# Adjacent feature blocks, modulation chunks of 2 by 1024 columns, and routing weights of places by rounded products with two columns

## The edit

Block `k` now holds the 128 adjacent features `128 k` to `128 k + 127`, with the weights repacked on the way in. A modulation chunk holds 2 of the 8 feature blocks for all 1024 columns of one modulation row, so that a row takes four chunks, products have 256 columns in place of 64, and rows are stored with runs of 256 values. The products for the places' weights take `sel` and `extra` as rounded float32 (one pass), with the weights as a pair of columns, rounded value and rest, which VectorE adds afterwards. The repacking of `w_in`, `w_router`, `moe_gate_up`, `moe_down` and `b_mod` follows the same layouts and is left out below.

```diff
-MOD_CHUNKS = 6 * D // 256
+MOD_PARTS = 4
+MOD_COLS = D // 4
+MOD_CHUNKS = 6 * MOD_PARTS
...
+    dw_pairs = nc.alloc_sbuf_tensor_at("dw_pairs", [P, TT, EPG + OCTS, 2], F32R, offset=region_v_at + 4 * (1536 + LG_AT + 4))
...
-        return mod_dram[l, c:c + 1, i0 * D:(i0 + n) * D].rearrange("a (b j n) -> a b j n", j=4, n=64)
+        return mod_dram[l, c:c + 1, i0 * D:(i0 + n) * D].rearrange("a (r j n) -> a r j n", j=4, n=MOD_COLS)
...
-                w = loaded("mod", g, c).rearrange("p (k n) -> p k n", k=K8)
-                for k in range(K8):
+                w = loaded("mod", g, c).rearrange("p (k n) -> p k n", k=2)
+                row, part = c // MOD_PARTS * MOD_COLS, c % MOD_PARTS
+                for k in range(2):
                     for j in range(4):
-                        mm = pe.matmul(ps[MOD_BANK[g]][32 * j:32 * j + 32, c * 64:c * 64 + 64], cT[:, k, :],
-                                       w[:, k, j * 64:j * 64 + 64], start=(k == 0), stop=(k == K8 - 1),
+                        mm = pe.matmul(ps[MOD_BANK[g]][32 * j:32 * j + 32, row:row + MOD_COLS], cT[:, 2 * part + k, :],
+                                       w[:, k, j * MOD_COLS:(j + 1) * MOD_COLS], start=(part == 0 and k == 0), stop=(part == MOD_PARTS - 1 and k == 1),
                                        tile_position=(0, 32 * j), skip_group_check=True)
...
-                    mm = pe.transpose(ps[banks[k]][:, t * P:(t + 1) * P], h[:, t, k:D:K8], ident)
+                    mm = pe.transpose(ps[banks[k]][:, t * P:(t + 1) * P], h[:, t, k * P:(k + 1) * P], ident)
...
-                        mm = pe.transpose(ps[2 * t + half][:, k * P:(k + 1) * P], h[:, t, 4 * half + k:D:K8], ident)
+                        mm = pe.transpose(ps[2 * t + half][:, k * P:(k + 1) * P], h[:, t, (4 * half + k) * P:(4 * half + k + 1) * P], ident)
...
-                        mm = pe.matmul(ps[gather_bank(o, k)][:, 0:TOK], src[:, t, k:D:K8], sel[:, t, :, :].rearrange("p v n -> p (v n)"),
+                        mm = pe.matmul(ps[gather_bank(o, k)][:, 0:TOK], src[:, t, k * P:(k + 1) * P], sel[:, t, :, :].rearrange("p v n -> p (v n)"),
                                        start=(t == 0 and i == 0), stop=(t == TT - 1 and i == 1))
...
-                out = ps[3 if o else 7][:, TOK + v:TOK + v + 1]
+                out = ps[3 if o else 7][:, TOK + 2 * v:TOK + 2 * v + 2]
...
-                    mm = pe.matmul(out, sel[:, t, v, :].bitcast(F32), dw8[:, t, q:q + 1], start=(t == 0), stop=(t == TT - 1 and v < 2))
+                    mm = pe.matmul(out, sel[:, t, v, :], dw_pairs[:, t, q, :], start=(t == 0), stop=(t == TT - 1 and v < 2))
                 if v == 2:
                     for t in range(TT):
-                        mm = pe.matmul(out, extra[:, t, :].bitcast(F32), dif[:, t, o:o + 1], start=False, stop=(t == TT - 1))
+                        mm = pe.matmul(out, extra[:, t, :], dw_pairs[:, t, EPG + o, :], start=False, stop=(t == TT - 1))
...
-                        mm = pe.transpose(ps[4 + v // 2][:, at_:at_ + P], hd[:, v, k:FF:2], ident)
+                        mm = pe.transpose(ps[4 + v // 2][:, at_:at_ + P], hd[:, v, k * P:(k + 1) * P], ident)
...
-                dve.tensor_copy(rt[:, COL_AT + VISITS * (o % 2):COL_AT + VISITS * (o % 2 + 1)], ps[3 if o else 7][:, TOK:TOK + VISITS])\
+                pairs = ps[3 if o else 7][:, TOK:TOK + 2 * VISITS].rearrange("p (v n) -> p v n", n=2)
+                dve.tensor_reduce(rt[:, COL_AT + VISITS * (o % 2):COL_AT + VISITS * (o % 2 + 1)], pairs, AX.X, ALU.add)\
                     .then_inc(e["w_col"], 1)
...
-            dve.tensor_tensor(col3(DIF_AT, OCTS), dw8[:, :, 0:OCTS], dw8[:, :, OCTS:EPG], ALU.subtract).then_inc(s["tgt"], 1)
+            link(dve.tensor_tensor(col3(DIF_AT, OCTS), dw8[:, :, 0:OCTS], dw8[:, :, OCTS:EPG], ALU.subtract))
+            for values, q, n in ((dw8, 0, EPG), (col3(DIF_AT, OCTS), EPG, OCTS)):
+                link(dve.tensor_copy(dw_pairs[:, :, q:q + n, 0], values))
+                last = dve.tensor_tensor(dw_pairs[:, :, q:q + n, 1], values, dw_pairs[:, :, q:q + n, 0].bitcast(F32), ALU.subtract)
+            last.then_inc(s["tgt"], 1)
...
-        w_mod=np.asarray(w["w_mod"]).reshape(DEPTH, P, K8, MOD_CHUNKS, 256).transpose(0, 3, 1, 2, 4).reshape(DEPTH, MOD_CHUNKS, P, -1),
+        w_mod=np.asarray(w["w_mod"]).reshape(DEPTH, P, MOD_PARTS, 2, 6, D).transpose(0, 4, 2, 1, 3, 5).reshape(DEPTH, MOD_CHUNKS, P, -1),
```

More of the change, by code:

```diff
@@ L380, in store_group @@
         for c in range(2):
-            dst = mod_rows(g // 3, c, g % 3 * 2, 2).rearrange("a b j n -> (a j) b n")
+            dst = mod_rows(g // 3, c, g % 3 * 2, 2).rearrange("a r j n -> (a j) r n")
             src = mod_sums[c:P:32, g * 512:(g + 1) * 512]
-            engine.dma_start(dst, src.rearrange("p (b n) -> p b n", n=64)).then_inc(s[done], 16)
+            engine.dma_start(dst, src.rearrange("p (r n) -> p r n", n=MOD_COLS)).then_inc(s[done], 16)
     def norms(l, which, i=TT):
@@ L958, in _ @@
             chosen = rt[:, M_AT:M_AT + TT * EXPERTS].rearrange("p (t n) -> p t n", t=TT)
-            dw8 = rt[:, DW_AT:DW_AT + TT * EPG].rearrange("p (t n) -> p t n", t=TT)
-            dif = rt[:, DIF_AT:DIF_AT + TT * OCTS].rearrange("p (t n) -> p t n", t=TT)
             counts = ps[7][:, 0:(TT + 1) * EXPERTS].rearrange("p (t n) -> p t n", t=TT + 1)
@@ L1188, in _ @@
                             for i, src in enumerate((h_hi_again, h_lo)):
-                                mm = pe.matmul(ps[3][:, 0:2 * P], src[:, t, k:D:K8], sel[:, t, 0:2, :].rearrange("p b n -> p (b n)"),
+                                mm = pe.matmul(ps[3][:, 0:2 * P], src[:, t, k * P:(k + 1) * P], sel[:, t, 0:2, :].rearrange("p b n -> p (b n)"),
                                                start=(t == 0 and i == 0), stop=(t == TT - 1 and i == 1))
@@ L1222, in _ @@
                             at_ = (2 * b + k) * P
-                            mm = pe.transpose(ps[2][:, at_:at_ + P], hd[:, b, k:FF:2], ident)
+                            mm = pe.transpose(ps[2][:, at_:at_ + P], hd[:, b, k * P:(k + 1) * P], ident)
                     mm.then_inc(r["multiplied"], 1)
@@ L2336, in packed @@
     w1[:, :EMB] = np.asarray(w["hy_f_w1"])
-    w_in = [np.asarray(w["w_in"])[:, :, c0:c0 + n].reshape(DEPTH, -1) for c0, n in IN_CHUNKS]
+    w_in = [np.asarray(w["w_in"])[:, :, c0:c0 + n].reshape(DEPTH, K8, P, n).transpose(0, 2, 1, 3).reshape(DEPTH, -1) for c0, n in IN_CHUNKS]
     return dict(
-        w_mod=np.asarray(w["w_mod"]).reshape(DEPTH, P, K8, MOD_CHUNKS, 256).transpose(0, 3, 1, 2, 4).reshape(DEPTH, MOD_CHUNKS, P, -1),
+        w_mod=np.asarray(w["w_mod"]).reshape(DEPTH, P, MOD_PARTS, 2, 6, D).transpose(0, 4, 2, 1, 3, 5).reshape(DEPTH, MOD_CHUNKS, P, -1),
         w_in=np.concatenate(w_in, 1),
@@ L2347, in packed @@
         mla_wuq=np.concatenate([wuq, wuq[..., [64 + (n ^ 1) for n in range(ROPE)]]], 4).transpose(0, 2, 1, 3, 4).reshape(DEPTH, P, -1),
-        b_mod=np.asarray(w["b_mod"]).reshape(DEPTH, MOD_CHUNKS, 4, 64).transpose(2, 0, 1, 3).reshape(4, -1),
+        b_mod=np.asarray(w["b_mod"]).reshape(DEPTH, 6, 4, MOD_COLS).transpose(2, 0, 1, 3).reshape(4, -1),
         mla_wukv=wukv.reshape(DEPTH, P, -1),
-        w_router=router.reshape(DEPTH, P, -1),
-        moe_gate_up=np.stack([by_oct(n).reshape(DEPTH, 2, 2, 2, OCTS, P, K8, FF).transpose(0, 4, 6, 1, 5, 2, 3, 7)
+        w_router=router.reshape(DEPTH, K8, P, 36).transpose(0, 2, 1, 3).reshape(DEPTH, P, -1),
+        moe_gate_up=np.stack([by_oct(n).reshape(DEPTH, 2, 2, 2, OCTS, K8, P, FF).transpose(0, 4, 5, 1, 6, 2, 3, 7)
                               for n in ("moe_w_gate", "moe_w_up")], 7).reshape(DEPTH, OCTS, K8, 2, P, CHUNK),
-        moe_down=by_oct("moe_w_down").reshape(DEPTH, 2, 2, 2, OCTS, P, 2, 2, 512).transpose(0, 4, 7, 6, 1, 5, 2, 3, 8)
+        moe_down=by_oct("moe_w_down").reshape(DEPTH, 2, 2, 2, OCTS, 2, P, 2, 512).transpose(0, 4, 7, 5, 1, 6, 2, 3, 8)
         .reshape(DEPTH, OCTS, 4, 2, P, CHUNK),
```

## What the kernel has to compute

```python
mod = (jax.nn.silu(cond) @ p['w_mod'] + p['b_mod']).reshape(cond.shape[0], 1, 6, D)
sh1, sc1, g1, sh2, sc2, g2 = [mod[:, :, i] for i in range(6)]
h = x * (1 + sc1) + sh1
mixed, ckv, kpe = token_mixers(h, rope, ctx_cache, p)      # begins with h @ p['w_in']
x = layer_norm(ALPHA * x + g1 * mixed, p['ln1_g'], p['ln1_b'])
h = x * (1 + sc2) + sh2
x = layer_norm(ALPHA * x + g2 * hier_moe(h, p), p['ln2_g'], p['ln2_b'])

def hier_moe(h, p):                                        # t = h as rows of tokens
    ...
    dense_w = jnp.sum(jax.nn.one_hot(flat, MOE_N_EXPERTS, dtype=F32) * top_w[..., None], 1)
    gate = jnp.einsum('td,edf->tef', t, p['moe_w_gate'])
    up = jnp.einsum('td,edf->tef', t, p['moe_w_up'])
    hid = jax.nn.silu(gate) * up * dense_w[..., None]
    return jnp.einsum('tef,efd->td', hid, p['moe_w_down']).reshape(B, L, D)
```

## Where the time went without the edit

| | before |
|---|---|
| runs, us | 1162.66, 1176.59, 1177.17 (median 1176.59) |
| profiled execution | its own time is not listed apart from these; its span is 1164.0 us |
| mean granted TensorE clock | 0.924 |
| TensorE products busy | 1007.6 us (87%), 8162 instructions |
| TensorE weight loads busy | 590.2 us (51%) |
| VectorE busy | 554.6 us (48%) |
| ScalarE busy | 345.4 us (30%) |
| DMA | 309.54 MB, mean 266 GB/s, 48669 packets |

### Profiler output for the unedited kernel

How to read it: one execution, slowest core, us unless ns; L and a number is a source line. 1 busy time by engine, 2 the same in 40 slices (tenths; PEclk the granted TensorE clock), 3 DMA queues, 4 the chain that set the end, 5 groups by cost and what they waited for, 6 DMA issues and landing times. The chain is left out here.

```text
span 1164.0 us, 19801 instructions
## 1 busy us (share of the span) xinstructions
PE 1007.6 (87%) x8162; PEld 590.2 (51%) x8162; DVE 554.6 (48%) x1239; ACT 345.4 (30%) x728; POOL 82.8 (7%) x94
## 2 busy tenths in 40 slices
PE   3789887899968999999977999889968999999982
PEld 2457567765445634445323757655445644435321
DVE  4640152577563343241568515677563242341467
ACT  2220001354222333333322211445222432323331
POOL 1110000010230000000001600000230000000000
PEclk9589999999978989999988899999968999998997
DMA  9888867730377689899984524010377689898971
GB/s 347 335 316 333 358 233 275 279 128 19 145 277 296 275 334 420 349 420 389 418 344 172 203 76 131 36 55 19 145 288 292 268 358 421 347 419 337 387 333 57
DMA packets 48669, 309.54 MB, mean 266 GB/s; under 512 B 6083, under 2 KB 6340, under 8 KB 15788
## 3 DMA queue, kind: packets, MB, share of 16 engines
q1 hardware_dynamic: 40380, 275.66, 58.9%
q0 software_dynamic: 7424, 30.27, 7.5%
q10 hardware_dynamic: 760, 2.19, 0.6%
HBM read 303.11 MB, written 4.98 MB: 265 GB/s over the span
## 5 line engine op out<-in xcount | busy, mean ns | idle before, releaser
L980 PE MATMUL bank<-sel,h_hi 128*128 128x384 f32 x192 | 83.8, 437 | 9.4 <-DVE sel L2000 9.4
L887 PE MATMUL bank<-ring,act_t 128*128 128x512 f32 x192 | 84.4, 596 | 0.0
L980 PEld LDWEIGHTS bank<-sel,h_hi 128*128 128x128 f32 x192 | 64.4, 335 | 29.6 <-issue 23.4
L980 PE MATMUL bank<-sel,h_lo 128*128 128x384 f32 x192 | 78.9, 411 | 0.0
L1427 ACT ACTIVATE arena<-bank 128x384 f32<-128x384 f32 x64 | 31.4, 491 | 156.8 <-PE bank L980 156.8
L1001 PE MATMUL bank<-ring,arena 128*32 128x512 f32 x480 | 60.7, 624 | 15.3 <-DVE act_t L2038 11.3
L650 PE MATMUL bank<-ring,arena 128*32 128x64 f32 x2560 | 47.8, 236 | 23.6 <-DMA ring<-in_w_mod 15.9
L1089 PE MATMUL bank<-y_hi,selT 128*128 128x512 f32 x144 | 61.6, 428 | 7.0 <-DVE y_lo L2061 6.7
L980 PEld LDWEIGHTS bank<-sel,h_lo 128*128 128x128 f32 x192 | 65.2, 340 | 0.0
L723 PE MATMUL bank<-act_t,ring 128*128 128x384 f32 x192 | 64.4, 496 | 0.0
L650 PEld LDWEIGHTS bank<-ring,arena 128*32 128x32 f32 x2560 | 42.9, 120 | 35.4 <-issue 21.2
(11 more groups left out here) (332 smaller groups left out, 1764.4 us busy)
## 6 DMA issues: line engine op xcount, KB each, us to landing
ring<-in_moe_gate_up SPq DMA_DIRECT2D x60, 1024.0 KB, 9.5
region_k<-in_moe_gate_up SPq DMA_DIRECT2D x44, 1024.0 KB, 8.2
ring<-in_w_mod SPq DMA_DIRECT2D x40, 1024.0 KB, 8.3
ring<-in_moe_down SPq DMA_DIRECT2D x32, 1024.0 KB, 9.2
arena<-in_moe_down SPq DMA_DIRECT2D x28, 1024.0 KB, 9.2
arena<-in_moe_gate_up SPq DMA_DIRECT2D x20, 1024.0 KB, 10.0
ring<-in_w_in SPq DMA_DIRECT2D x9, 1024.0 KB, 9.6
region_k<-in_w_mod SPq DMA_DIRECT2D x8, 1024.0 KB, 9.4
```

The costliest lines, as they stand in the source:

```text
L887: mm = pe.matmul(ps[2 * t + half][:, :], act_t[:, 2 * c + k, t * P:(t + 1) * P], w[:, k, half * 512:(half + 1) * 512], start=(c == 0 and k ...
L980: mm = pe.matmul(ps[gather_bank(o, k)][:, 0:TOK], src[:, t, k:D:K8], sel[:, t, :, :].rearrange("p v n -> p (v n)"), start=(t == 0 and i == ...
```

## Expected

The prediction took TensorE and the DMA stream to limit the expert stage in turns. From 1163 to 1177 us it took off 28 us (22 experts, 3 transposes, 3 front) and predicted 1143 us, range 1122 to 1162.

## Measured

Faster: a run takes 4.5% less time than it did.

The changed kernel takes 1118.5 us (median of four, 1113.5 to 1122.0) against 1171.7 us for the kernel before on the same chip; the ratio is 0.9553, with a 95% interval of 0.9492 to 0.9614. It is 53 us faster.

A forecast was written before the change was run, and what follows sets the result against it.

The forecast's parts named there:

- The direction: Whole kernel: faster by over 2% had chance 0.66, within 2% 0.30, slower 0.04.
- in the experts the mechanism: Expert stage: shorter gather loads and one-pass place weights free TensorE time, part lost to longer weight waits; 22 us gained.
- the modulation products gain little: Front: a quarter of the instructions with four times the columns is the same streaming; 3 us counted for the front.
- The gathers: Expert stage: contiguous weight loads cut each gather product from 264 to 205 to 215 ns, about 20 us of TensorE time.
- The place weights: Expert stage: one pass halves the instructions and saves about 11 us; VectorE pair instructions cost about 1 us a layer.
- 22 of 31: Expert stage: of 31 us in gathers and place weights, 22 us show; middle groups hand part to longer weight waits.
- the steps of some 10 us in the chain: Expert stage: once per group of experts, a weight load of about 10 us the stream still owes breaks TensorE's chain.
- the forecast's strongest way to another side: Expert stage: if the weight stream sets the end, kernel stays at about 1165 us; within 2% had chance 0.30.
- The transposes: Transposes: the change may give 2 to 3 us; 3 us counted in the sum.

## Afterwards

### Why the kernel got faster, and by more than forecast

Forecast were 1143 us, 28 us less than before, with 1122 as the lower end; the kernel took 1118.5 us, 53 us less. Two things made most of it: gathers whose stationary operand is adjacent in memory, 23 us, and modulation products that no longer outrun their instructions, 17 us. The direction was right, and in the experts the mechanism too, with its size too small (22 us forecast, 29.3 us by the profiled executions). The step that failed is the one on the front: "the modulation products gain little: ... a quarter of the instructions with four times the columns is the same streaming", with 3 us counted there. The streaming is indeed the same, 1.99 us for two chunks before and 1.93 us after. But TensorE also waited for instructions between these products, and the forecast had no term for that.

**The front of layer 0: 17 us of the 53.** With the modulation chunks alone the kernel took 1152.2 us against 1169.5 us. The kernel before stopped five times among its modulation products, for 13.4 us in all and up to 3.6 us at once, in the middle of chunks that had landed, and once more for 1.8 us at a later product. The profile named no engine and no transfer for these stops ("issue"), but each ended 1.2 to 1.4 us after a packet of 16,384 bytes of instructions had landed: the stop of 3.54 us ended at 141.66 us, the packet had landed at 140.45 us. Cutting the changed kernel's products back to 64 columns, with layout and store rows left as changed, brought them back (14.0 us in six stops, five of them at the same products of the stream), and cost 16.7 us: 1135.2 against 1118.5 us. With 128 columns, on the same chip as the run with 64, there is no such stop and the time is 1118.6 us. So the number of instructions per time made the front long, not the layout. Two successive stops before lie 255 products apart. Between 76 and 232 us the instruction queue brought 22 packets before and 9 after.

The Trainium skill, "Runtime: NRT & Kernel Launch", section "Instruction fetch mechanics", says that an engine's instructions arrive by its own DMA queue in blocks of 16 KiB, 256 instructions, and that crossing a block is mostly hidden. The trace agrees on the size: all 68 packets of that queue before are of 16,384 bytes; and 255 products with their 255 weight loads are two such blocks less two instructions. It does not agree that the crossing is hidden: here it took up to 3.6 us. That the block came late because it stood behind the weight stream is argued and was not tested: the DMA engines were at a share of 1.00 during the stop of 3.54 us, but at 0.43 over the longest, of 3.63 us, and the packets themselves took 0.9 to 1.4 us at the stops as between them.

A stop cost more than its length. After the stop of 3.54 us TensorE's granted clock was 0.50 for 3 us, and 32 projection products took 12.09 us in place of 10.59 us. Against that, a wait for VectorE in the front grew from 0.81 to 4.51 us once the stops were gone. In all, TensorE's idle time in the front fell by 11.6 us and the busy time of its products by 8.0 us.

**The gathers: 23 us, the largest part.** With the adjacent blocks alone the kernel took 1146.5 us against 1169.5 us. The forecast had the mechanism, a weight load of 335 ns with every eighth element, and had its size too small: it put the product at 205 to 215 ns and the gain at 20 us of TensorE time. Measured, twelve products went from 3.17 to 2.29 us, 264 to 191 ns, and the load to 195 ns; times 384 products that is 28 us. The estimate scaled the time of six products of 512 columns by columns, but the time of a group isn't in step with its products: after the change 12 gather products took 2.29 us and 36 took 6.52 us, so each further product adds 176 ns and some 0.18 us come once per group.

The Trainium skill, "SBUF — State Buffer", section "Door 1: The DMA port swizzle (why `[64,N]` ≈ `[32,N]`)", says that each access that crosses to a new line of 16 bytes, which is four float32, pays a penalty. The trace agrees: eight float32 apart the load took 335 ns, adjacent 195 ns.

**The place weights: 6 us.** These products find the routing weight of each place. With the rounded products alone the kernel took 1163.8 us against 1169.5 us. The forecast counted 11 us of TensorE time; the groups of twelve, 1.43 us, became groups of six, 0.76 us, and all those of an oct, one of the four groups of eight experts in a layer, went from 2.93 us (0.76 + 1.43 + 0.74) to 1.52 us (0.42 + 0.76 + 0.34), 11 us over eight octs, as counted. Only the first oct of each layer became shorter by it, 4.6 and 3.9 us; that is more than the 2.8 us of its two sets of products, and the rest was not traced.

**What the stream took back.** Together gathers and place weights gave 29.3 us in the experts in the profiled executions, of some 39 us of TensorE time (28 and 11); the forecast had 22 of 31. In the first octs 21.2 us came through, 11.6 and 9.6 us. In the other three octs of a layer, 2.0 and 6.1 us did. There TensorE's products were busy 10.5 us less in layer 0 and 11.5 us less in layer 1, but its waits for expert weights grew from 1.6 to 10.1 us and from 2.3 to 7.1 us. The forecast took the steps of some 10 us in the chain for waits of TensorE; they are transfers, and TensorE stood idle for only 1.0 to 1.1 us at the end of the two in layer 1. An oct's 24 chunks of 1.05 MB came every 65.6 us before, 384 GB/s, and every 62.0 us after, 406 GB/s, near the 423 GB/s of the fastest slices of the profile. That the stream would take all was the forecast's strongest way to another side; it happened in part, in these octs.

**The transposes: nothing.** 2 to 3 us were forecast. The loads of those at the start of a layer became shorter, 193 to 162 ns in the median, but a group of 24 took 2.84 us in place of 2.94.

**Between the layers: 2.9 us lost.** Between the last scatter product of layer 0 and layer 1's first projection product the changed kernel takes 25.9 us in place of 23.0. The filter products there begin after a longer wait. Before:

```profile
628.57 9.38 PE L619 MATMUL bank<-region_k,ropeT 64*128 64x512 f32 x12 [2.97 <-DVE region_s L2073]
```

and after:

```profile
602.78 10.39 PE L622 MATMUL bank<-region_k,ropeT 64*128 64x512 f32 x12 [9.12 <-issue]
```

By the same sign this is a wait for instructions. After the change a packet of instructions landed at 595.51 us and the first weight load of these products began at 597.12 us; its product began only at 602.78 us, 1.5 us after the next packet had landed at 601.29 us. Before, load and product began together, 1.5 us after one packet. So the edge of a block of instructions now falls between the two. With the place weights alone, which have fewer instructions, it falls there too (a wait of 8.3 us, 24.2 us for the stretch), and with the chunks or the blocks alone it does not (23.1 and 23.0 us).

**What is left open.** By the stretches of the profiles the parts add up, 19.0 us (front, chunks alone), 23.3 us (experts, blocks alone) and 5.7 us (experts, place weights alone) against 19.6 and 29.3 us; by the medians of whole runs they make 46 of the 53 us, and the other 7 us are not attributed.

### What to carry to other kernels

An idle stretch that the profile puts down to "issue" in the middle of a burst of short products can be the supply of instructions. Count the products between such stops, look whether they lie at a fixed distance and whether each ends just after a packet of instructions has landed, and make products longer before anything else: here 128 columns were enough and 64 were not. Keep the stationary operand of a product adjacent in memory, or repack it once ahead of time. What TensorE saves in a stage counts in full only until the stream of weights is the limit.

### What the hardware showed that was not expected

Short products in four strips, 15.5 ns apart (128 in 1.99 us), outran their instructions; at 31 ns (64 in 1.96 us) they did not. After a stop TensorE began 1.2 to 1.5 us behind the landing of the packet. A stop of about 3.5 us cost another 1.5 us through the clock (12.09 against 10.59 us for the next 32 products).

Setting the start of a sum on one piece of a bank dropped what other pieces of the same bank had summed: with a start on each of four interleaved pieces the rows were incomplete, with one start for all four they were whole. The Trainium skill, "PSUM — Partial Sum Buffer", section "🔬 PSUM: the matmul accumulator", says that a start clears the marks of the whole bank in the strips written; these two runs agree.
